# A hybrid decoder layer on eight cores: waiting loads issued from ScalarE's queue, cache tables in one load, weight differences in pieces of 256 columns

## The diff under test

SyncE's queue keeps the weight loads with no other wait between them, up to tile 32; the stores of the caches and of K, V, MK and MV come behind them. The two mask tables, the cache tables and the gains and residual are issued by ScalarE, at fixed places in its program. The six cache tables become one array and one load, three small tables another. GpSimd's differences of 512 columns become two instructions of 256 columns. The squares and the high and low parts of the memory tokens are made at other tiles (M_AT), and GpSimd adds the squares in three portions (M_ADDS); some buffers change place for it.

```diff
-M_AT = {"Z0": (0, 1), "Z1": (2, 3), "Z2": (4, 5), "M0": (6, 7)}
+M_AT = {"Z1": (0,), "Z2": (1, 2, 3), "M0": (4, 5), "M1": (6, 7)}
+M_ADDS = {"M0": range(1, 4), "M1": range(4, 6), "Z3": range(6, 8)}
...
@@ sync
-            for n in range(4, 7):
+            for n in range(4, 8):
                 load_w(n)
-            sp.wait_ge(h_ready, KT)
-            sp.wait_ge(squares, KT)
-            sp.dma_start(bias[:], bias_d[0]).then_inc(bias_loaded, 16)
             for to, of in ((seen, seen_d), (sink, sinks.to_broadcast([P, NH]))):
                 sp.dma_start(to[:], of).then_inc(swa_loaded, 16)
-            load_w(7)
+            for n in range(8, 10):
+                load_w(n)
             sp.dma_start(m_t[:], mt_d).then_inc(mt_loaded, 16)
-            for n in range(8, 11):
-                load_w(n)
-            sp.wait_ge(sw_max, 3)
-            sp.dma_start(bias[:], bias_d[1]).then_inc(bias_loaded, 16)
-            for n in range(11, 14):
+            for n in range(10, 14):
                 load_w(n)
             for to, of in ((st_in, state_d), (cwt, cw_d)):
                 sp.dma_start(to[:], of).then_inc(conv_loaded, 16)
-            for n in range(14, 18):
+            for n in range(14, N_TILES - LATE):
                 load_w(n)
-
-            sp.wait_ge(sw_s, NH * NBLK)
-            for to, of in ((kt_s, kt_d), (v_c, cache_v), (mkt_s, mkt_d), (mv_c, cache_mv), (bias_s, bias_s_d),
-                           (sink_s, sink_s_d)):
-                sp.dma_start(to[:], of).then_inc(cache_loaded, 16)
-            for n in range(18, 22):
-                load_w(n)
-
-            sp.wait_ge(sw_exp, 3 * NBLK)
-            sp.wait_ge(proj_done, AT["MV1"] + 1)
-            for to, of in ((g_post, post_g.to_broadcast([P, D])), (g_post_s, post_gs), (quarters, quarters_d),
-                           (xs_res, xs_q), (res, x_rows.rearrange("(b p) d -> p b d", p=P))):
-                sp.dma_start(to[:], of).then_inc(post_loaded, 16)
-
             sp.dma_start(k_old, ck_old).then_inc(stored, 16)
...
-            for n in range(22, N_TILES):
+            for n in range(N_TILES - LATE, N_TILES):
                 load_w(n)
@@ gpsimd
-                    pool.tensor_tensor(w_lo[slot][:, part], raw[:, part], w_hi[slot][:, part].bitcast(F32),
-                                       ALU.subtract).then_inc(pool_split, 1)
+                    for at in range(part.start, part.stop, D // 4):
+                        cols = slice(at, at + D // 4)
+                        last = pool.tensor_tensor(w_lo[slot][:, cols], raw[:, cols], w_hi[slot][:, cols].bitcast(F32), ALU.subtract)
+                    last.then_inc(pool_split, 1)
...
-                if name == "M0":
-                    add_squares(m_squares, msq, MSQ, range(KT), msq_sum, m_adds)
+                if name in M_ADDS:
+                    add_squares(m_squares, msq, M_ADDS[name], msq_sum, m_adds)
@@ scalar
+            def load_bias(i):
+                if i == 0:
+                    act.wait_ge(h_ready, KT)
+                else:
+                    act.wait_ge(sw_max, 3 * i)
+                act.dma_start(bias[:], bias_d[i]).then_inc(bias_loaded, 16)
+
+            def load_cache():
+                act.wait_ge(sw_s, NH * NBLK)
+                act.dma_start(cache[:], cache_d).then_inc(cache_loaded, 16)
+
+            def load_post():
+                act.wait_ge(sw_exp, 3 * NBLK)
+                act.wait_ge(proj_done, AT["MV1"] + 1)
+                act.dma_start(g_post[:], post_g.to_broadcast([P, D])).then_inc(post_loaded, 16)
+                act.dma_start(small[:], small_d).then_inc(post_loaded, 16)
+                act.dma_start(res[:], x_rows.rearrange("(b p) d -> p b d", p=P)).then_inc(post_loaded, 16)
...
+                if name == "Q0":
+                    load_bias(0)
+                if name == after(SWA_S[0]):
+                    load_bias(1)
+                if name == after(SWA_S[1]):
+                    load_cache()
+                if name == "CC0":
+                    load_post()
```

More of the change, by code:

```diff
@@ L141, in split_of, with layer @@
     return False, VEC_HALVES.index((n, half)) + 1
-def layer(nc, xt_d, mt_d, x_rows, weights, bias_d, seen_d, ident_d, quarters_d, post_g, post_gs, cw_d, state_d,
-          sinks, sink_s_d, bias_s_d, kt_d, cache_v, mkt_d, cache_mv, ck_old, cv_old, xs_q,
+def layer(nc, xt_d, mt_d, x_rows, weights, bias_d, seen_d, ident_d, post_g, small_d, cw_d, state_d, sinks, cache_d,
+          ck_old, cv_old,
           y_prompt, y_sample, conv_p, k_p, v_p, mk_p, mv_p, conv_s, k_old, k_new, v_old, v_new):
@@ L187, in layer @@
         (m_t,) = shared(nc.sbuf_base, m_lo_at, [("m_t", [P, KT, NM])])
-        o_nat, g_post_s, xs_res, o_nat_s, quarters = shared(nc.sbuf_base, m_at, [
-            ("o_nat", [P, NBLK, D]), ("g_post_s", [P, SG]), ("xs_res", [P, SG]),
-            ("o_nat_s", [P, SG]), ("quarters", [P, P])])
+        o_nat, o_nat_s, small = shared(nc.sbuf_base, m_at, [
+            ("o_nat", [P, NBLK, D]), ("o_nat_s", [P, SG]), ("small", [P, 2 * SG + P])])
+        g_post_s, xs_res, quarters = small[:, 0:SG], small[:, SG:2 * SG], small[:, 2 * SG:]
         w_raw = [sb(f"w_raw{s}", [P, D]) for s in range(RAW)]
@@ L193, in layer @@
         w_lo = [sb(f"w_lo{s}", [P, D], F32R) for s in range(WS)]
[L196 to L199, removed]
+        y_hi, y_lo = sb("y_hi", [P, KT, OWN], F32R), sb("y_lo", [P, KT, OWN], F32R)
         y_s = sb("y_s", [P, KT, 32])
@@ L214, in layer @@
         v_sb, vn_s = sb("v_sb", [P, 1 + NBLK, NKV, HD]), sb("vn_s", [ST, P])
+        mk_at = here()
         mk_sb, mv_sb = sb("mk_sb", [P, 2, NM]), sb("mv_sb", [P, 2, NM])
+        (m_diag,) = shared(nc.sbuf_base, mk_at, [("m_diag", [P, NM])])
         seen, ident, ones = sb("seen", [P, 2, W]), sb("ident", [P, P]), sb("ones", [P, P])
@@ L224, in layer @@
         NC_OUT = OWN + TAPS - 1 + ST
+        conv_at = here()
         cc_t, u_buf = sb("cc_t", [P, NC_OUT]), sb("u_buf", [P, 3, NU])
-        c_at = here()
         c_t = sb("c_t", [P, NC_OUT])
-        (m_diag,) = shared(nc.sbuf_base, c_at, [("m_diag", [P, NM])])
         cb_t, g_t, cy_t = sb("cb_t", [P, NOUT]), sb("g_t", [P, NOUT]), sb("cy_t", [P, OWN])
+        (msq,) = shared(nc.sbuf_base, conv_at, [("msq", [P, MSQ, NM])])
         st_in, cwt = sb("st_in", [P, 3, TAPS - 1]), sb("cwt", [P, 3, TAPS])
@@ L247, in layer @@
         s_at = here()
-        kt_s, v_c = sb("kt_s", [P, W]), sb("v_c", [W, P])
-        mkt_s, mv_c = sb("mkt_s", [P, 2, NM]), sb("mv_c", [P, 2, NM])
-        bias_s, sink_s = sb("bias_s", [32, W + ST]), sb("sink_s", [32, 1])
+        cache = sb("cache", [P, W + P + 4 * NM + W + ST + 1])
+        kt_s, v_c = cache[:, 0:W], cache[:, W:W + P]
+        mkt_s = cache[:, 2 * W:2 * W + 2 * NM].rearrange("p (k t) -> p k t", k=2)
+        mv_c = cache[:, 2 * W + 2 * NM:2 * W + 4 * NM].rearrange("p (k t) -> p k t", k=2)
+        bias_s = cache[0:32, 2 * W + 4 * NM:3 * W + 4 * NM + ST]
+        sink_s = cache[0:32, 3 * W + 4 * NM + ST:3 * W + 4 * NM + ST + 1]
         prob_s, mprob_s = sb("prob_s", [32, W + ST]), sb("mprob_s", [64, NM])
@@ L416, in _ @@
             sp.dma_start(k_p, k_sb[:, SAMPLE - W:SAMPLE]).then_inc(stored, 16)
+            sp.dma_start(k_new, k_sb[:, SAMPLE:NT]).then_inc(stored, 16)
             sp.wait_ge(v_ready, 1)
             sp.dma_start(v_p, v_sb[:, NBLK, :, :]).then_inc(stored, 16)
-            sp.dma_start(k_new, k_sb[:, SAMPLE:NT]).then_inc(stored, 16)
             sp.dma_start(v_new, vn_s[:]).then_inc(stored, 16)
@@ L451, in split, with add_squares @@
                     pool.wait_ge(w_his, ACT_HALVES.index((n, half)) + 1)
-                    pool.tensor_tensor(w_lo[slot][:, part], raw[:, part], w_hi[slot][:, part].bitcast(F32),
-                                       ALU.subtract).then_inc(pool_split, 1)
+                    for at in range(part.start, part.stop, D // 4):
+                        cols = slice(at, at + D // 4)
+                        last = pool.tensor_tensor(w_lo[slot][:, cols], raw[:, cols], w_hi[slot][:, cols].bitcast(F32), ALU.subtract)
+                    last.then_inc(pool_split, 1)
             def power(out, of, n, signal):
                 pool.tensor_tensor(out, of, neg_half[:, 0:n], ALU.pow).then_inc(signal, 1)
-            def add_squares(made, squares_of, ring, ks, total, added):
-                for i, k in enumerate(ks[1:]):
+            def add_squares(made, squares_of, ks, total, added):
+                for k in ks:
                     pool.wait_ge(made, k + 1)
-                    if i:
-                        pool.wait_ge(added, i)
-                    pool.tensor_tensor(total[:], total[:] if i else squares_of[:, ks[0], :], squares_of[:, k % ring, :],
+                    if k > 1:
+                        pool.wait_ge(added, k - 1)
+                    pool.tensor_tensor(total[:], total[:] if k > 1 else squares_of[:, 0, :], squares_of[:, k, :],
                                        ALU.add).then_inc(added, 1)
@@ L497, in _ @@
```

(63 more changed lines are left out.)

## What the kernel has to compute

```python
def project_in(x, pre_g, w_in):
    z = rms_norm(x, pre_g) @ w_in            # (rows, 1024) @ (1024, 3072), float32
    return jnp.split(z, points, axis=-1)     # cb, cc, ch, cz, q, k, v, sz, mq, mz
# layer, for the prompt and for the samples:
u = cc * ch
y_conv = cb * short_conv(u, conv_w) * silu(cz)                # 3 taps, 384 channels
y_swa = softmax([q k^T / 8 - alibi, sink]) @ v * silu(sz)     # window 128, 6 heads, 2 kv heads
y_mem = softmax(mq mk^T / 8) @ mv * silu(mz)                  # mk, mv = rms_norm(mem) @ w_mem, 4 heads
y = x + rms_norm(concat(y_conv, y_swa, y_mem) @ w_out, post_g)
```

## The kernel as it stood

| | before |
|---|---|
| time, median of 3 runs | 176.59 us (174.6 to 177.85) |
| the profiled execution's own time | 175.48 us |
| its span, slowest core | 173.7 us (cores 164.1 to 173.7) |
| granted TensorE clock, by core | 0.94 to 0.96 |
| TensorE busy | 145.7 us (84%) |
| VectorE busy | 101.4 us (58%) |
| ScalarE busy | 89.3 us (51%) |
| GpSimd busy | 71.9 us (41%) |
| moved by DMA | 27.57 MB, mean 159 GB/s |
| GpSimd's 128x512 differences of weights | 32, 44.9 us busy, mean 1423 ns |
| SyncE's load of a 512 KB weight tile | 30, 10.0 us from issue to landing (median) |

### One profiled run, no edit

How to read it: one execution, slowest core, us unless ns; L and a number is a source line. 1 busy time by engine, 2 the same in 40 slices (tenths; PEclk the granted TensorE clock), 3 DMA queues, 4 the chain that set the end, 5 groups by cost and what they waited for, 6 DMA issues and landing times.

```text
span 173.7 us, 2865 instructions; the slowest of 8 cores (164.1 to 173.7 us)
## 1 busy us (share of the span) xinstructions
PE 145.7 (84%) x1058; PEld 130.3 (75%) x1058; DVE 101.4 (58%) x221; ACT 89.3 (51%) x224; POOL 71.9 (41%) x71
## 2 busy tenths in 40 slices
PE   7896989989648099489999991299999999999990
PEld 7786988979537079489899981189989998688850
DVE  0464994749972997975594650146836665302393
ACT  3368978699513961970453900765858033502340
POOL 1008571488500498260275000565358816430031
PEclk9999999999987969969999999579999999999999
DMA  4989999920098970785006899997252006700024
GB/s 79 267 190 294 308 276 343 309 106 2 0 256 234 298 238 11 180 310 149 0 0 135 202 228 139 297 296 208 107 163 78 4 0 196 169 4 0 0 121 151
DMA packets 11366, 27.57 MB, mean 159 GB/s; under 512 B 2804, under 2 KB 4792, under 8 KB 11224
## 3 DMA queue, kind: packets, MB, share of 16 engines
q1 hardware_dynamic: 11352, 27.39, 56.0%
HBM read 26.00 MB, written 1.51 MB: 158 GB/s over the span
## 4 chain that ended last, share of the span: by engine, by line
PE 46%; DMA 22%; DVE 9%; SPq 8%; ACT 7%; issue 5%; POOL 2%; POOLq 0%; ACTq 0%; DVEq 0%
PE pj L542 23%; PE pa L542 22%; DMA w_raw<-in_weights 16%; DMA x_g<-in_xt 6%; ACT w_hi L847 2%; DVE m_lo L1084 2%; SPq L364 2%; DVE s_sb L1194 2%; ACT prob L908 2%; DVE w_lo L1067 2%; SPq L411 1%; DVE pt L1214 1%; SPq L416 1%; SPq L359 1%; SPq L414 1%
## 5 line engine op out<-in xcount | busy, mean ns | idle before, releaser
L452 POOL TENSOR_TENSOR w_lo<-w_raw,w_hi 128x512 fp32r<-128x512 f32 x32 | 44.9, 1423 | 47.2 <-ACT w_hi L847 47.2
L542 PE MATMUL pj<-h_hi,w_hi 128*128 128x260 f32 (+2 forms) x176 | 53.8, 306 | 2.3 <-DVE h_lo L1078 1.9
L542 PE MATMUL pj<-h_lo,w_hi 128*128 128x260 f32 (+2 forms) x176 | 51.7, 294 | 0.0
L542 PE MATMUL pj<-h_hi,w_lo 128*128 128x260 f32 (+2 forms) x176 | 51.4, 292 | 0.0
L847 ACT ACTIVATE w_hi<-w_raw 128x512 fp32r<-128x512 f32 x65 | 37.1, 622 | 20.1 <-DMA w_raw<-in_weights 20.1
L542 PEld LDWEIGHTS pj<-h_hi,w_hi 128*128 128x128 f32 x176 | 34.3, 195 | 5.8 <-issue 2.3
L1067 DVE TENSOR_TENSOR w_lo<-w_raw,w_hi 128x512 fp32r<-128x512 f32 x34 | 31.3, 956 | 11.1 <-ACT w_hi L847 11.0
L542 PEld LDWEIGHTS pj<-h_lo,w_hi 128*128 128x128 f32 x176 | 34.3, 195 | 0.0
L542 PEld LDWEIGHTS pj<-h_hi,w_lo 128*128 128x128 f32 x176 | 34.1, 194 | 0.0
L542 PE MATMUL pa<-w_hi,y_hi 128*128 128x512 f32 x32 | 12.6, 393 | 0.0
L542 PE MATMUL pa<-w_lo,y_hi 128*128 128x512 f32 x32 | 12.5, 391 | 0.0
(11 more groups left out here) (205 smaller groups left out, 286.8 us busy)
## 6 DMA issues: line engine op xcount, KB each, us to landing
w_raw<-in_weights SPq DMA_DIRECT2D x30, 512.0 KB, 10.0
w_raw<-in_weights SPq DMA_DIRECT2D x6, 256.0 KB, 8.5
bias<-in_bias SPq DMA_DIRECT2D x2, 768.0 KB, 5.8
late_raw<-in_weights SPq DMA_DIRECT2D x3, 512.0 KB, 6.7
x_g<-in_xt SPq DMA_DIRECT2D x3, 388.0 KB, 10.7
m_t<-in_mt SPq DMA_DIRECT2D x1, 1024.0 KB, 10.4
res<-in_x_rows SPq DMA_DIRECT2D x1, 1024.0 KB, 12.2
g_post<-in_post_g SPq DMA_DIRECT2D x1, 512.0 KB, 5.0
```

The lines of the kernel that those rows point to most:

```text
L452: pool.tensor_tensor(w_lo[slot][:, part], raw[:, part], w_hi[slot][:, part].bitcast(F32), ALU.subtract).then_inc(pool_split, 1)
L542: return pe.matmul(out, lhsT, rhs, start=start, stop=stop)
```

## Forecast, written ahead of the run

The prediction took TensorE, busy 145.7 of 173.7 us, to stand still for weights that SyncE's queue had not asked for; 10.7 + 1 + 1.5 - 2.5 = 10.7 us off 176.6 gave 166.0 us, range 159.5 to 172.

## Measured

Run time went down by 7.6%.

The changed kernel takes 161.61 us (median of 10 runs, 160.4 to 173.46), the kernel before 177.18 us (median of 10, 173.68 to 178.25). The ratio is 0.924, with a 95% interval of 0.918 to 0.930: 7.6% less. In three executions of the changed kernel one pair of cores ran at a granted clock of 0.80 to 0.86 and took 168 to 171 us, hence the upper end; the ratios, here and in the experiments, leave such slow executions out. The forecast was 166.0 us, in a range of 159.5 to 172.

What follows compares the result with a forecast made beforehand.

Steps and rivals of the forecast that it cites:

- Both holes: TensorE's idle time from 47 to 57 and 100 to 111 us, 4.6 and 6.1 us, should close: 10.7 us.
- the wait for the projection MV1: SyncE's queue waits 13.2 us on MV1 before the gains; the next weight tile then takes 9.83 us on the chain.
- the softmax stage: From 57 to 75 us TensorE idles 3.8 and 3.0 us, but VectorE's work stays; only 1 us was counted as gain.
- 2.5 us were set against the gain: Cost of ScalarE's issue time on six loads, and of softmax and VectorE becoming the limit sooner: some 2.5 us.
- The rival: ScalarE stands on waits before its loads, starts late on next tiles; time ends near 178 us; chance of slower 0.04.
- 1.5 us were to come from the clock: From 47 to 75 and 100 to 111 us, full clock would save about 2.5 us, of which 1.5 was counted.
- The first 36 us: The start of the kernel, which should stay as it is, like the output stage; no gain was counted there.
- Pieces of 256 columns: GpSimd's differences of weights in shorter instructions, counted as nothing either way.
- a second queue: Rival set for the experiments: the gain needs a second issuing queue; SyncE alone, reordered, would give 0.95 to 0.975; no chance given.

## Afterwards

### Why the prediction held, and where its sum was off

The main cause of the measured 7.6% is that SyncE issues loads strictly in program order, and weight tiles stood behind waits and stores that had nothing to do with them. With only the issue of these loads moved to ScalarE, and the stores behind the weights, the old kernel took 162.7 us against 176.3 (ratio 0.925); the whole change has 0.924.

- Both holes were to close. Right. These are two stretches of the kernel before, 47 to 57 and 100 to 111 us, in which TensorE idled 4.6 and 6.1 us for a tile not yet asked for. TensorE idled 11.4 us from 47 to 75 us; in the stretch that answers to it in the changed kernel, 46 to 66 us, it idles 5.2, and from 73 to 128 us nowhere. With only the mask tables issued by ScalarE the kernel took 166.8 and 168.6 us in the two executions that can be compared (0.946 and 0.957); with only gains, residual and stores moved 170.4 (ratio 0.976). In the mean of the eight profiled cores the first shortened the stage from the first transposes of the probabilities to the memory norms by 5.3 us, the second the stage behind the memory norms by 3.3.
- What held the second tile back was only in part what the prediction named. It named the wait for the projection MV1 ahead of the gains. After this wait had ended, at 90.4 us, the queue issued five loads and then, for 7.1 us, eight stores, which the prediction does not mention, before it asked for the tile at 99.8 us. With the stores alone moved behind the weights, and the wait left in place, the kernel took 173.3 us (ratio 0.984), and the stage behind the memory norms was already 2.7 us shorter in the mean core; taking the wait, the gains and the residual out as well brought it to 3.3.
- VectorE was to keep the softmax stage. Right. The prediction took back only 1 of the 6.8 us of idle time from 57 to 75 us. From 46 to 66 us in the changed kernel VectorE is busy for 19.86 of 20 us while TensorE idles the 5.2.
- 2.5 us were set against the gain, for ScalarE's issues and for new limits. This term was too large. The six issues take 0.33 to 0.45 us each, 2.3 us in all, but only one of them, 0.33 us, stands on the chain that ended last. A new wait did appear, 2.0 us of VectorE for the first mask table, in a stage that became faster all the same. The rival, that ScalarE would stand on the waits ahead of its loads and start late on the next tiles, did not come: in the profiled core its instructions follow each other without idle time around all six issues.
- 1.5 us were to come from the clock. Near. TensorE is busy 145.7 us before and 142.7 after for the same instructions, but 1.1 of these 3.0 us lie ahead of the first transposes of the probabilities, where the granted clock is 1.00 in both kernels. In the two stages in which it is below 1.00 the busy time fell by 1.3 and 0.6 us, with the clock from 0.86 to 0.89 and from 0.95 to 0.96.
- The first 36 us were to stay as they are. Missed. A third wait, for the squares of x ahead of the first mask table, held the queue for 7.9 us, just when the tiles for the first attention stage should have been asked for. The first transpose comes 3.4 us earlier after the change (4.0 in the mean core). Part of it is this wait: the first transpose came at 49.7 to 50.4 us in the mean core of the four kernels that leave this table in SyncE's queue, and at 47.8 and 48.1 in the two that issue it from ScalarE but keep the memory squares and the 512 columns of the kernel before. With every load still issued by SyncE, but the later waits placed where they are due to be met, the kernel took 164.4 us (ratio 0.943, interval 0.937 to 0.949), 1.7 us more than with ScalarE issuing; this third wait was the one left in place, 6.2 us long. That it accounts for the difference is argued from where the time lies, not shown by a run of its own. The other 2 us or so (48.1 to 45.7) come with the rest of the change; with 512 columns put back it is 46.5, so mostly not with the pieces but with the moved memory squares, the merged tables or the buffers, which no run separates.
- Pieces of 256 columns were to count as nothing. Not refuted by the metric: with 512 columns put back the changed kernel took 164.0 us, ratio 0.930 (0.919 to 0.941) against 0.924 (0.918 to 0.930). But the mean span of the eight cores speaks for about 2 us: 159.3 (158.8 to 160.1) against 157.2 (156.6 to 158.2). From the first transposes of the probabilities to the memory norms, where VectorE is the limit, every core took 20.5 us with the pieces and 21.5 to 23.6 without (one profiled execution of each).
- In all, the prediction forecast 10.7 us and 15.6 were measured. Measured between the two profiled cores it is 12.3 us of idle time and 3.0 of busy time, with the costs already inside the first number. The mechanism was right. But the third wait and the pieces were not in the sum, its clock term was a little low and its cost too high. All of these err to the same side, so the forecast of 166.0 us missed by 4.4 and only the width of the range held it.

That a second queue would be needed was a rival, and it fell: reordering SyncE's queue alone brought 12.2 of the 13.6 us in the medians (5.7 of 7.5% by the ratios). The Trainium skill, page "DMA: Bandwidth & Descriptors", section "Issuing engines are not separate DMA queues", says that loads issued by different engines share the same 16 DMA engines, and that a second issuing engine only saves the time that it takes to initiate them. By that rule the other engine should bring little by itself, and this case agrees: 164.4 us without it, 162.7 with it. What ScalarE's queue brought here was that a wait in it does not stop the weights.

### What to carry to other kernels

A queue that feeds the bottleneck should meet no wait but its own buffer: look in the profile for the longest single wait of each issuing queue, then at what the next load in that queue is and who stands idle until it lands. Stores belong in the same count: eight small ones took 7.1 us of issue time ahead of a weight tile, and moving them alone gave 1.6%. The metric is the slowest of eight cores, and that one varies: read the mean of the cores beside it, which here showed what the pieces and the stores were worth where the slowest core left it open. A load with a wait can go to another engine at a point of its program where the wait is nearly met, or stay in the same queue, later; both worked here.

### What the runs showed of the hardware

One and the same kind of transfer varies widely in time between cores. The last three weight tiles (512 KB each), asked for at the same point of every core's program, landed 3.3 to 5.2 us after issue in one core of the changed kernel and in up to 15.9 us in another. Where one took 18.3 us or a little more, as in the slowest core of three other kernels, it came onto the chain. In one of them, with gains, residual and stores moved, that core took 92.5 us behind the memory norms and the other seven 90.6 to 90.9, so it cost about 2 us. The changed kernel's cores lie within 3.6 us of each other, those of the kernel before within 9.6. What the transfers collide with was not tested.

VectorE's 512-column differences of weights took 671 ns at the least in both kernels, but 1778 ns at the most before and 1228 after (the slowest cores; 1529 in another core of the changed kernel). With GpSimd's instructions back at 512 columns and nothing else changed it was 1775 again. GpSimd's instructions beside them took at the least 1262 ns in one piece and 719 in pieces of 256 columns, so the longest delay shrank with the length of the neighbour's instruction (from 1.1 to 0.56 us). Lines of the two engines' differences, before and then after (duration in ns: least, median, most):

```profile
L1067 DVE TENSOR_TENSOR w_lo<-w_raw,w_hi x34: 671/686/1778, 6.1 to 145.0; 128x512 fp32r<-128x512 f32 x34
L452 POOL TENSOR_TENSOR w_lo<-w_raw,w_hi x32: 1262/1296/1974, 13.4 to 147.5; 128x512 fp32r<-128x512 f32 x32
```

```profile
L437 POOL TENSOR_TENSOR w_lo<-w_raw,w_hi x64: 719/738/1424, 12.5 to 132.9; 128x256 fp32r<-128x256 f32 x64
L1082 DVE TENSOR_TENSOR w_lo<-w_raw,w_hi x34: 671/687/1228, 4.2 to 129.6; 128x512 fp32r<-128x512 f32 x34
```

The Trainium skill, page "SBUF — State Buffer", says in section "Who interferes with whom" that a VectorE instruction with two SBUF inputs contends with a GpSimd instruction that reads SBUF, and in its summary of rules for kernel authors that the second one to issue is blocked until the first finishes. These durations agree: the longest delay stays below the length of one GpSimd instruction, 1.11 of 1.26 us before and 0.56 of 0.72 after; only the 1529 ns, 0.86 us of delay, need more than one. The price of the pieces is GpSimd's own time, 51.5 us against 44.9 for the same columns.

The clock still falls behind a pause of TensorE. After the 3.39 us pause ahead of the memory norms the granted clock is 0.54 from 66 to 73 us, close to the lower of its two levels (1.2 of 2.4 GHz), and 1.00 again from 73 us on. A pause of 3.0 to 3.7 us at this place is in every kernel that ran.
